# Attentions in pairs of units: scores and transposes of two units at one place, turned four steps behind

## The chip, the cores and the metric

The kernel runs on one core of one Trainium2 chip. The metric is the device time of one execution in microseconds (us). Each kernel is run several times and the median counts.

## What is computed

Two transformer-like blocks of float32 work on 512 tokens of 1024 features, one after the other. Three attentions are in them: in the first block a forgetting attention of 8 heads (causal, with a cumulated gate added to the scores) and a chunk-band attention of 8 heads (with a relative bias), in the second block a block-causal attention of 16 heads whose queries and keys have 64 plain and 32 rotary features. All have the form

```
sc  = einsum('bhqd,bhkd->bhqk', q, k) * scale + bias     # or the mask's NEG
p   = softmax(sc, axis=-1)
out = einsum('bhqk,bhkd->bhqd', p, v)
```

Around them stand dense products: `x @ w_in`, the gates and branches, `w_out`, the two feed-forward layers, and in the second block a GLA and an RWKV-7 recurrence. The changed lines touch the attentions alone.

## The kernel before

All dense products run through `Gemm`. A job is one weight matrix, a sub is one tile of its output (128 features by 512 tokens) with kt steps over the input features. In each step TensorE issues three products of 512 columns, high by high, low by high and high by low (L640 to L642), since each operand is split into two fp32r parts. The weights come by DMA from SP, ScalarE makes their high part (`split_high`, L615) and VectorE their low part (`split_low`, L623). A sub's result is taken out of its bank by an epilogue, in these stages mostly by ScalarE (L1015, L1049).

The attentions are hooks in this stream (`PairAttention`, from L1824). A unit is one head and one block of 128 queries; it sees 128, 256, 384 or 512 keys. Eight units make a pair of heads: units 0 and 1 are the two heads with 128 keys, 2 and 3 those with 256, and so on. Step m of an attention has a place, a number of subs such as 41.6, and every engine does its part of step m when its own stream comes to this place:

- TensorE (`tensor`): the scores of unit m (`scores`, L1880), the transposes of unit m - TURN (`turn`, L1889, one per 128 keys), and for every eighth unit the products of a pair of heads with the values (`multiply`, L1925) of unit m - VALUES.
- VectorE (`vector`): bias and minimum of unit m (`least`, L1970 and L1973; the scores are negated), then the scaling of the exponentials of unit m - 1 by the inverse sum (`scale`, L1979 and L1981).
- ScalarE (`scalar`): the copy of the transposed unit m - TURN out of its bank (`keep_turned`, L1995), then the exponential of unit m with its sum (L2008).

Two banks hold scores, so `scores` of unit m waits until the exponential of unit m - 2 is done. The probabilities lie in RING buffers. TURN is 2 and RING 3 in the first block, TURN 3 and RING 4 in the second. Between two places TensorE does the products of the subs. In the first block the places lie 0.315 subs apart; a sub has eight steps (5.5 us), and the second attention there (`apart=True`) scores the units m and m + 1 together at the place of the even one, while all the rest stays one unit at a place:

```
if m >= 2:
    e.wait_ge(*self.exped.at(m - 1))
```

In the second block (`mla`) the jobs are shorter. `places_over` spreads 16 places evenly over the subs of one quad of heads (kt 6 for qr and qn, 2 for kn), and the last quad takes `LAST_PLACES`: three places in the last sub of qn3, 13 in the first two subs of mix1, which run together, and behind them the steps that finish. mix1 reads the attention's own result; `MixSplit` splits it into act_hi (ScalarE, L2063, L2072) and act_lo (VectorE, L2069, L2076), for the pairs of heads 0 to 5 at SPLIT_STEPS and for the last two straight from the bank.

Of the kernel before, what the change touches and what calls it, by code (L numbers as in the profile page):

```python
# [8 lines left out]
F32 = mybir.dt.float32  # L9
# [7 lines left out]
P = 128  # L17
T = 512
D = 1024
KD = D // P  # L20
NT = T // P
HD = 64
# [15 lines left out]
class Signal:  # L38


    def __init__(self, sem):
        self.sem, self.base = sem, 0
# [705 lines left out]
class Hook:  # L748
# [3 lines left out]
    def tensor(self, e, a, b):  # L752
        return
# [552 lines left out]
class Norm(Hook):  # L1306
# [3 lines left out]
    RING, LATE_SQUARES = T * 4, False  # L1310
# [286 lines left out]
def tile_of(x, at=0):  # L1597
    return lambda k: x[:, at + k, :]
# [227 lines left out]
class PairAttention(Hook):  # L1826
# [5 lines left out]
    GROUPS = ((0, 1, 2, 3),)  # L1832
    LAST_GROUPS = ((0, 1, 2), (3,))

    def __init__(self, core, bank, places, queries, keys, values, out, added, ready, before=None, apart=False, turn=2,
                 split=None):
        self.core, self.UNITS = core, len(places)
        self.PAIRS = self.UNITS // 8
        self.TURN, self.VALUES, self.OUT, self.RING = turn, turn + 1, turn + 2, turn + 1
        last, step = places[-1], places[-1] - places[-2]  # L1840
        self.places = list(places) + [last + step * (n + 1) for n in range(self.OUT + 1)]
        self.queries, self.keys, self.values, self.out, self.added, self.ready = queries, keys, values, out, added, ready
        self.before, self.apart, self.split = before, apart, split
        self.score, self.turned, self.o_bank = bank[0:2], bank[2:4], bank[4:6]
        self.probs, self.probs_T, self.far, self.neg_max, self.sums, self.inverse = core.pair_attention_space
        self.blocks = self.probs_T[:, :, :].rearrange("p r (c q) -> p r c q", q=P)
        units = ("scored", "maxed", "exped", "inverted", "scaled", "turned_p", "ready_p")
        self.scored, self.maxed, self.exped, self.inverted, self.scaled, self.turned_p, self.ready_p = (
            Span(core.sig(f"a_{s}"), self.UNITS) for s in units)
        self.multiplied = Span(core.sig("a_multiplied"), sum(len(self.groups(r)) for r in range(self.PAIRS)))  # L1850
        self.kept = Span(core.sig("a_kept"), self.PAIRS)
        self.steps = range(self.UNITS + self.OUT + 1)
        self.far_units = 0
        self.seen = Span(core.sig("a_far_seen"), sum(self.added(head, keys).shape[1] < keys
                                                     for head, _, keys in map(self.unit, range(self.UNITS))))
# [13 lines left out]

    def scores(self, e, n, units):

        for m in range(n, n + units):
            self.ready(e, m)
            if m >= 2:
                e.wait_ge(*self.exped.at(m - 1))
        for m in range(n, n + units):
            head, i, keys = self.unit(m)
            e.matmul(self.score[m % 2][:, 0:keys], self.queries(head)[:, P * i:P * i + P], self.keys(head)[:, 0:keys],  # L1880
                     start=True, stop=True).then_inc(self.scored.sem, 1)
# [46 lines left out]

    def tensor(self, e, a, b):
        for m in self.steps_in(a, b):  # L1930
            if m < self.UNITS:
                if not self.apart:
                    self.scores(e, m, 1)
                elif m % 2 == 0:
                    self.scores(e, m, 2)
            if 0 <= m - self.TURN < self.UNITS:
                self.turn(e, m - self.TURN)
            if 0 <= m - self.VALUES < self.UNITS:
                self.multiply(e, m - self.VALUES)

# [77 lines left out]
                self.split.scalar_step(e, m)  # L2018


def pair_attention_space(core, ctx, at=None):
    if at is None:
        probs, probs_T = [core.sb(ctx, "probs", [P, 3, T])], core.sb(ctx, "probs_T", [P, NT + 1, T])
    else:
        probs = [core.alias(f"probs{n}", [P, 2, T], F32, at_n) for n, at_n in enumerate(at[0:2])]
        probs_T = core.alias("probs_T", [P, NT + 1, T], F32, at[2])
    core.pair_attention_space = ([tile[:, n, :] for tile in probs for n in range(tile.shape[1])], probs_T,
                                 core.sb(ctx, "far_min", [P, 4]), core.sb(ctx, "neg_max", [P, 4]), core.sb(ctx, "exp_sums", [P, 4]),
                                 core.sb(ctx, "inverse_sums", [P, 4]))
# [2001 lines left out]
def first_attentions(core, ctx, A, scratch, o, o_at, wide, wide_at):  # L4031
# [9 lines left out]
    pair_attention_space(core, ctx)  # L4041
# [50 lines left out]
    fox = PairAttention(core, bank[2:8], [first + 0.25 + 0.315 * n for n in range(32)], lambda head: qs[0:HD + 1, head, :],  # L4092
                    lambda head: ks[0:HD + 1, head, :], values_of(fox_v), tile_of(o), causal, fox_ready)
    chk = PairAttention(core, bank[2:8], [second + 0.25 + 0.315 * n for n in range(32)], head_rows(chk_q), head_rows(chk_k), values_of(chk_v),
                    tile_of(o, 4), near_bias, chk_ready, fox, apart=True)
    g.late = range(first, len(g.subs) - 1)
    g.run(start, relative, forget, fox, chk)
    core.stage_no += 1
# [114 lines left out]
def even_out_to_end(core, ctx, A, o, o_at, out):  # L4213
# [6 lines left out]
    bank = [core.ps(ctx, f"bank{n}", [P, T]) for n in range(8)]  # L4220
# [3 lines left out]
    qs, ks = (core.alias(f"mla_{s}", [P, 2, 4, T], F32, hid_at + n * KD * size) for n, s in enumerate("qk"))  # L4224
# [43 lines left out]
    for quad in range(4):  # L4268
# [5 lines left out]
    split = MixSplit(core, tile_of(o), tile_of(core.AH), tile_of(core.AL), SPLIT_STEPS, core.weights.used.at(J["qn3"].parts[-1].g + 1))  # L4274
# [6 lines left out]
    head, v0 = g.edges["kv", "head"], g.start_of(J["v0"])  # L4281
# [3 lines left out]
                   ready=lambda k, h: J["kv"].epilogue.there(g, g.sub_of(J["kv"], k, 1)))  # L4285
# [5 lines left out]
                  ready=lambda k, h: J["q"].epilogue.there(g, g.sub_of(J["q"], k, 1)))  # L4291
# [29 lines left out]
    def of_quad(tensor):  # L4321
        return lambda head: tensor[0:HD + ROPE, head // 4 % 2, head % 4, :]

    places = []
    for quad in range(4):
        span = [(g.last_sub(J[f"qn{quad}"], 1).n, 4.1)] if quad else []
        if quad < 3:
            rotary, keys, plain = (g.start_of(J[f"{s}{quad + 1}"]) for s in ("qr", "kn", "qn"))
            span += [(rotary, 4.1), (keys, 1.4), (keys + 1, 1.4), (plain, 4.1)]
            places += places_over(span, 16, 2.0)  # L4330
        else:
            places += [span[0][0] + place for place in LAST_PLACES]
    mla = PairAttention(core, bank[2:8], places, of_quad(qs), of_quad(ks),
                        lambda kt, head: v[:, kt, HD * head:HD * head + HD], tile_of(o), causal, ready, turn=3, split=split)
# [8 lines left out]


SPLIT_STEPS = (51, 52, 53, 54, 55, 57)
LAST_PLACES = [0.5, 0.7, 0.9] + [1.03 + 0.11 * n for n in range(13)]


def places_over(span, n, behind):

    total, found = sum(t for _, t in span) - behind, []
    for i in range(n):
        left = behind + (i + 0.5) / n * total
        for sub, t in span:
            if left < t:
                found.append(sub + left / t)
                break
            left -= t
    return found
# [189 lines left out]
```

## Time and profile before

| | |
|---|---|
| median of 3 runs | 2141.05 us (2138.13 to 2141.56) |
| profiled execution | 2137.66 us, of it 2135.9 us span |
| TensorE busy | 2088.7 us, 98% |
| VectorE busy | 1186.4 us, 56% |
| ScalarE busy | 896.2 us, 42% |
| first attention (fox) | 93.2 to 187.6 us |
| second attention (chk) | 196.5 to 288.9 us |
| third attention (mla) | 1588.2 to 1726.4 us |

The busy time is a share of the span in which an engine had an instruction under way. A matmul counts as busy until its modelled end, some 0.16 us after the next may start, so that two starts tell more of TensorE's pace than the busy time does.

### The profile page before, as it was taken

Reading aid. Unit: us, or ns where it says so; the run is one execution under the profiler, and the core shown is the slowest. Engines: PE = TensorE matmul, PEld = TensorE weight load, DVE = VectorE, ACT = ScalarE, POOL = GpSimd, SP = SyncE. Lnnn points to the kernel's source line nnn. Section 1 sums busy time; section 2 is a strip of 40 time slices with the busy share of each in tenths; the row PEclk is TensorE's granted clock in tenths of the full one; section 3 lists DMA queues with packets and bytes.
Section 4 is the critical chain, followed back from the end, with each engine's and each line's share of the span. In section 5 each row is a group of like instructions: output and inputs, shape, how many; then the busy total and the mean of one; then the engine's idle time right before and its main releaser. Section 6 shows DMA issues by size and latency. Waiting matters only on the chain.

```text
span 2135.9 us, 34330 instructions
## 1 busy us (share of the span) xinstructions
PE 2088.7 (98%) x13867; PEld 1746.9 (82%) x13867; DVE 1186.4 (56%) x2035; ACT 896.2 (42%) x1572; POOL 504.9 (24%) x488
## 2 busy tenths in 40 slices
PE   8999999999999999999999999999999899999998
PEld 7877678988888887867878899899876578899887
DVE  5244546454343455557667678486555646576335
ACT  5454552342232335235444244243566634344231
POOL 4000000100000011111336466282431118363000
PEclk9999999999999999999999999999999999999999
DMA  5312223233333323200022333333342113334321
GB/s 171 98 50 70 60 84 105 70 109 94 97 96 98 102 80 88 76 27 2 3 65 82 93 104 100 99 100 110 89 88 65 51 52 91 94 97 141 99 89 60
DMA packets 338377, 178.65 MB, mean 84 GB/s; under 512 B 42246, under 2 KB 329140, under 8 KB 338220
## 3 DMA queue, kind: packets, MB, share of 16 engines
q1 hardware_dynamic: 335932, 170.75, 28.5%
q0 software_dynamic: 2288, 5.70, 0.9%
q8 instruction: 111, 1.82, 0.4%
q14 instruction: 46, 0.38, 0.1%
HBM read 171.61 MB, written 2.11 MB: 81 GB/s over the span
## 4 chain that ended last, share of the span: by engine, by line
PE 42%; DVE 4%; ACT 2%; issue 1%; POOL 1%; DMA 0%; DVEq 0%; ACTq 0%; POOLq 0%
PE bank L640 9%; PE bank L641 9%; PE bank L642 9%; PE bank L879 4%; PE bank L881 4%; PE bank L880 4%; PE bank L1880 1%; PE bank L1925 1%; DVE w_lo L623 1%; ACT w_hi L615 1%; PE bank L1889 1%; POOL x L1529 0%; PE bank L1389 0%; DVE seven_t_lo L980 0%; DVE bank L1973 0%
## 5 line engine op out<-in xcount | busy, mean ns | idle before, releaser
L640 PE MATMUL bank<-act_hi,w_hi 128*128 128x512 f32 (+1 forms) x1552 | 573.7, 370 | 9.5 <-DVE act_lo L1438 2.4
L623 DVE TENSOR_TENSOR w_lo<-w,w_hi 128x1024 fp32r<-128x1024 f32 (+2 forms) x312 | 404.5, 1299 | 308.9 <-ACT w_hi L615 308.6
L642 PE MATMUL bank<-act_hi,w_lo 128*128 128x512 f32 (+1 forms) x1552 | 554.1, 357 | 0.0
L641 PE MATMUL bank<-act_lo,w_hi 128*128 128x512 f32 (+1 forms) x1552 | 553.7, 357 | 0.0
L615 ACT ACTIVATE w_hi<-w 128x1024 fp32r<-128x1024 f32 (+2 forms) x313 | 314.1, 1011 | 294.1 <-PE bank L642 259.5
L640 PEld LDWEIGHTS bank<-act_hi,w_hi 128*128 128x128 f32 x1552 | 293.2, 189 | 63.0 <-issue 16.6
L642 PEld LDWEIGHTS bank<-act_hi,w_lo 128*128 128x128 f32 x1552 | 293.1, 189 | 43.6
L641 PEld LDWEIGHTS bank<-act_lo,w_hi 128*128 128x128 f32 x1552 | 293.7, 189 | 37.3 <-issue 0.7
L640 PE MATMUL bank<-hid_hi,w_hi 128*128 128x512 f32 (+1 forms) x672 | 248.5, 370 | 0.0
L641 PE MATMUL bank<-hid_lo,w_hi 128*128 128x512 f32 (+1 forms) x672 | 247.9, 369 | 0.0
L642 PE MATMUL bank<-hid_hi,w_lo 128*128 128x512 f32 (+1 forms) x672 | 247.9, 369 | 0.0
L1112 DVE SCALAR_TENSOR_TENSOR x<-x,bank 128x512 f32<-128x512 f32 (+1 forms) x116 | 68.5, 592 | 189.0 <-PE bank L642 188.9
L640 PEld LDWEIGHTS bank<-hid_hi,w_hi 128*128 128x128 f32 x672 | 126.6, 188 | 21.7 <-issue 0.2
L642 PEld LDWEIGHTS bank<-hid_hi,w_lo 128*128 128x128 f32 x672 | 126.6, 188 | 21.3
L641 PEld LDWEIGHTS bank<-hid_lo,w_hi 128*128 128x128 f32 x672 | 126.6, 188 | 21.2
L1438 POOL TENSOR_TENSOR act_lo<-x,act_hi 128x256 fp32r<-128x256 f32 x32 | 25.8, 805 | 352.5 <-ACT act_hi L1486 350.5
L879 PE MATMUL bank<-seven_t_hi,w_hi 128*128 128x256 f32 x384 | 108.1, 282 | 0.0
L880 PE MATMUL bank<-seven_t_lo,w_hi 128*128 128x256 f32 x384 | 107.9, 281 | 0.0
L881 PE MATMUL bank<-seven_t_hi,w_lo 128*128 128x256 f32 x384 | 107.6, 280 | 0.0
L1438 POOL TENSOR_TENSOR act_lo<-norm_y,act_hi 128x256 fp32r<-128x256 f32 x8 | 6.2, 774 | 373.8 <-ACT act_hi L1486 373.8
L1166 ACT ACTIVATE hid_hi<-tmp_y 128x512 fp32r<-128x512 f32 (+1 forms) x48 | 28.6, 597 | 153.0 <-DVE tmp_y L1181 90.1
L1995 ACT ACTIVATE probs_T<-bank 128x128 f32<-128x128 f32 (+3 forms) x128 | 55.9, 437 | 83.3 <-PE bank L1889 67.0
(554 smaller groups left out, 3546.2 us busy)
## 6 DMA issues: line engine op xcount, KB each, us to landing
w<-in_ffn_w_gate_up SPq DMA_DIRECT2D x76, 512.0 KB, 4.0
w<-in_w_in SPq DMA_DIRECT2D x41, 512.0 KB, 3.8
w<-in_w_up SPq DMA_DIRECT2D x32, 512.0 KB, 4.1
w<-in_w_down SPq DMA_DIRECT2D x32, 512.0 KB, 3.7
w<-in_ffn_w_down SPq DMA_DIRECT2D x32, 512.0 KB, 4.1
w<-in_even_w_in SPq DMA_DIRECT2D x27, 512.0 KB, 3.9
w<-in_ffn_w_down SPq DMA_DIRECT2D x16, 384.0 KB, 3.4
seven_w<-in_ffn_w_gate_up SPq DMA_DIRECT2D x24, 256.0 KB, 3.3
```

The source lines that it names most:

```text
L615: last = e.activation(self.split_of(part)[0][:, at], src, ACT.Copy)
L623: last = e.tensor_tensor(w_lo[:, at], src, w_hi[:, at].bitcast(F32), ALU.subtract)
L640: e.matmul(s.acc, *first, start=(k == 0), stop=False)
L641: e.matmul(s.acc, *second, start=False, stop=False)
L642: last = e.matmul(s.acc, *third, start=False, stop=(k == kt - 1))
L879: e.matmul(acc, w_hi[:, cols], high, start=k == 0, stop=False)
L880: e.matmul(acc, w_hi[:, cols], low, start=False, stop=False)
L881: last = e.matmul(acc, w_lo[:, cols], high, start=False, stop=k == 3)
L1112: e.scalar_tensor_tensor(out=x, in0=x, scalar=self.alpha, in1=s.acc, op0=ALU.mult, op1=ALU.add)\
L1166: e.activation(self.high(i)[:, s.cols], self.y[:, i % 2, s.cols], ACT.Copy).then_inc(g.act.sem, 1)
L1438: e.tensor_tensor(self.low(k)[:, self.spans[h]], self.out(h, k), self.high(k)[:, self.spans[h]].bitcast(F32), ALU.subtract).then_inc(lo.se ...
L1995: e.activation(self.kept_blocks(n), turned, ACT.Copy).then_inc(self.ready_p.sem, 1)
```

## The change

Both units of a pair now stand at one place on all engines. `places` lists each place twice (0.63 subs apart in the first block, eight different places for 16 units in `mla`). At the even step TensorE scores units m and m + 1, then turns units m - 4 and m - 3; the products with the values come at VALUES = 5. VectorE and ScalarE still go unit by unit, but both steps of a pair follow each other without any work of the subs between them. RING is 4 everywhere; the fourth buffer of the first two attentions is an alias in the last tile of `o`. The options `apart` and `turn` are gone. LAST_PLACES has eight places for pairs.

```diff
{DIFF}```

What moves, on TensorE in the third attention, at the scores with 128 and 256 keys (mla_k and mla_q are keys and queries, kv_hi and act_hi the input of the sub, ident and probs a transpose). Before:

```order
L1880 MATMUL bank_3<-mla_k_11174,mla_q_11173 128x128
L1889 MATMUL bank_3<-ident,probs_3_11181 128x128 x3
L640 MATMUL bank_3<-kv_hi_11175,w_hi_3 128x512
L641 MATMUL bank_3<-kv_lo_11176,w_hi_3 128x512
L642 MATMUL bank_3<-kv_hi_11175,w_lo_3 128x512
L1880 MATMUL bank_3<-mla_k_11174,mla_q_11173 128x128
L1889 MATMUL bank_3<-ident,probs_3_11182 128x128 x4
L640 MATMUL bank_3<-kv_hi_11175,w_hi_3 128x512
L641 MATMUL bank_3<-kv_lo_11176,w_hi_3 128x512
L642 MATMUL bank_3<-kv_hi_11175,w_lo_3 128x512
L1880 MATMUL bank_3<-mla_k_11174,mla_q_11173 128x256
```

After, at the same pair of heads:

```order
L1880 MATMUL bank_3<-mla_k_11173,mla_q_11172 128x128 x2
L1889 MATMUL bank_3<-ident,probs_3_11180 128x128 x6
L640 MATMUL bank_3<-kv_hi_11174,w_hi_3 128x512
L641 MATMUL bank_3<-kv_lo_11175,w_hi_3 128x512
L642 MATMUL bank_3<-kv_hi_11174,w_lo_3 128x512
L640 MATMUL bank_3<-kv_hi_11174,w_hi_3 128x512
L641 MATMUL bank_3<-kv_lo_11175,w_hi_3 128x512
L642 MATMUL bank_3<-kv_hi_11174,w_lo_3 128x512
L640 MATMUL bank_3<-kv_hi_11174,w_hi_3 128x512
L641 MATMUL bank_3<-kv_lo_11175,w_hi_3 128x512
L642 MATMUL bank_3<-kv_hi_11174,w_lo_3 128x512
L1880 MATMUL bank_3<-mla_k_11173,mla_q_11172 128x256 x2
```

Where two units with 128 keys stood three products apart and three more came before the next scores, both are scored together, six transposes follow, and nine products come before the next scores. Behind most other pairs it is six.

On ScalarE at about this place, before (probs_T is the copy of a transposed unit, probs and exp_sums the exponential, mla_qr and mla_k epilogues of subs, w_hi a weight split):

```order
L1015 ACTIVATE mla_qr_11179<-bank_3 128x512
L615 ACTIVATE w_hi_3<-w_2_0 128x1024
L1995 ACTIVATE probs_T_11183<-bank_3 128x384
L2008 ACTIVATE probs_3_11181,exp_sums<-bank_3,neg_max 128x128
L1049 ACTIVATE mla_k_11174<-bank_3 64x512 x2
L1995 ACTIVATE probs_T_11183<-bank_3 128x4x128
L2008 ACTIVATE probs_3_11181,exp_sums<-bank_3,neg_max 128x128
L1995 ACTIVATE probs_T_11183<-bank_3 128x512
L2008 ACTIVATE probs_3_11182,exp_sums<-bank_3,neg_max 128x256
L1049 ACTIVATE mla_k_11174<-bank_3 64x512 x2
```

After:

```order
L1015 ACTIVATE mla_qr_11178<-bank_3 128x512
L615 ACTIVATE w_hi_3<-w_2_0 128x1024
L1993 ACTIVATE probs_T_11182<-bank_3 128x3x128
L2006 ACTIVATE probs_3_11180,exp_sums<-bank_3,neg_max 128x128
L1993 ACTIVATE probs_T_11182<-bank_3 128x384
L2006 ACTIVATE probs_3_11180,exp_sums<-bank_3,neg_max 128x128
L1049 ACTIVATE mla_k_11173<-bank_3 64x512 x4
L1993 ACTIVATE probs_T_11182<-bank_3 128x4x128
L2006 ACTIVATE probs_3_11181,exp_sums<-bank_3,neg_max 128x256
L1993 ACTIVATE probs_T_11182<-bank_3 128x512
L2006 ACTIVATE probs_3_11181,exp_sums<-bank_3,neg_max 128x256
```

The epilogues of two subs, four instructions, now stand together behind both exponentials; before, two stood between them.

At the end of the third attention on TensorE, before:

```order
L1880 MATMUL bank_3<-mla_k_11174,mla_q_11173 128x512
L1889 MATMUL bank_3<-ident,probs_3_11182 128x128 x2
L640 MATMUL bank_3<-act_hi,w_hi_3 128x512
L641 MATMUL bank_3<-act_lo,w_hi_3 128x512
L642 MATMUL bank_3<-act_hi,w_lo_3 128x512
L640 MATMUL bank_3<-act_hi,w_hi_3 128x512
L641 MATMUL bank_3<-act_lo,w_hi_3 128x512
L642 MATMUL bank_3<-act_hi,w_lo_3 128x512
L1880 MATMUL bank_3<-mla_k_11174,mla_q_11173 128x512
L1889 MATMUL bank_3<-ident,probs_3_11181 128x128 x6
L640 MATMUL bank_3<-act_hi,w_hi_3 128x512
L641 MATMUL bank_3<-act_lo,w_hi_3 128x512
```

After:

```order
L1880 MATMUL bank_3<-mla_k_11173,mla_q_11172 128x512 x2
L1889 MATMUL bank_3<-ident,probs_3_11181 128x128 x4
L1889 MATMUL bank_3<-ident,probs_3_11180 128x128 x6
L640 MATMUL bank_3<-act_hi,w_hi_3 128x512
L641 MATMUL bank_3<-act_lo,w_hi_3 128x512
L642 MATMUL bank_3<-act_hi,w_lo_3 128x512
L640 MATMUL bank_3<-act_hi,w_hi_3 128x512
L641 MATMUL bank_3<-act_lo,w_hi_3 128x512
L642 MATMUL bank_3<-act_hi,w_lo_3 128x512
L1889 MATMUL bank_3<-ident,probs_3_11181 128x128 x8
```

The scores with 512 keys and the transposes of four units stand in one row. The last products with the values keep their distance to what stands before them, but their place moves from 2.79 subs (before the products of step k = 7 of mix1, which reads their own result) to 2.63 (before those of step k = 6).

## Rows read from the trace of the kernel before

**Rows 1.** Windows of the first and the third attention: span, then busy us of each engine, clock.
```profile
92.90:188.00 95.10, 95.08 (x464) 70.33 (x463) 44.39 (x141) 49.39 (x117) 0.00 (x0) 1.00 0.18 50
...
1588.00:1727.90 139.90, 130.41 (x660) 88.69 (x660) 82.11 (x282) 90.95 (x240) 25.16 (x54) 1.00 0.21 55
```

**Rows 2.** TensorE in order of time, first attention: start us, us, instruction.
```profile
98.80 0.40 PE L642 MATMUL bank<-act_hi,w_lo 128*128 128x512 f32 x1
99.03 0.60 PE L1880 MATMUL bank<-fox_k,fox_q 65*128 65x256 f32 x2
99.47 0.27 PE L1889 MATMUL bank<-ident,probs 128*128 128x128 f32 x1
...
99.81 0.40 PE L641 MATMUL bank<-act_lo,w_hi 128*128 128x512 f32 x1
```

**Rows 3.** Waits of TensorE, 195 to 300 us: total us, times, longest.
```profile
PE bank L1880 <- ACT probs L2008: 0.6, 2, 0.4
```

**Rows 4.** The same, 1550 to 1760 us.
```profile
PE bank L1880 <- ACT probs L2008: 6.6, 10, 1.8
```

**Rows 5.** TensorE, third attention: its first scores.
```profile
1588.24 0.46 PE L1880 MATMUL bank<-mla_k,mla_q 96*128 96x128 f32 x2 [0.70 <-DMA mla_q<-mla_qr]
```

**Rows 6.** TensorE, third attention: products with the values of one pair of heads.
```profile
1709.88 2.37 PE L1925 MATMUL bank<-probs_T,mla_v 128*64 128x512 f32 x16 [0.16 <-ACT probs_T L1995]
1712.18 0.50 PE L640 MATMUL bank<-act_hi,w_hi 128*128 128x512 f32 x1
```

**Rows 7.** TensorE, third attention: its last instructions and the product after them.
```profile
1725.34 1.09 PE L1925 MATMUL bank<-probs_T,mla_v 128*64 128x128 f32 x16
1727.85 0.50 PE L640 MATMUL bank<-act_hi,w_hi 128*128 128x512 f32 x1 [1.42 <-DVE act_lo L2076]
```

**Rows 8.** TensorE around the unit scored at 1670.55 us.
```profile
1668.25 0.39 PE L1880 MATMUL bank<-mla_k,mla_q 96*128 96x128 f32 x2
...
1669.38 0.40 PE L642 MATMUL bank<-kv_hi,w_lo 128*128 128x512 f32 x1
1670.55 0.70 PE L1880 MATMUL bank<-mla_k,mla_q 96*128 96x256 f32 x2 [0.77 <-ACT probs L2008]
```

**Rows 9.** VectorE at the same place.
```profile
1668.51 1.23 DVE L623 TENSOR_TENSOR w_lo<-w,w_hi 128x1024 fp32r<-128x1024 f32 x1 [1.73 <-ACT w_hi L615]
1669.65 0.29 DVE L1973 CUSTOM_DVE_ANT_0 bank<-bank,wide_mask 128x128 f32<-128x128 f32 x1
```

**Rows 10.** ScalarE at the same place and in the units after it.
```profile
1667.42 1.06 ACT L615 ACTIVATE w_hi<-w 128x1024 fp32r<-128x1024 f32 x1
...
1670.04 0.37 ACT L2008 ACTIVATE probs<-bank,neg_max 128x128 f32<-128x128 f32 x1 [1.18 <-DVE neg_max L1973]
...
1670.39 1.19 ACT L1049 ACTIVATE mla_k<-bank 64x512 f32<-64x512 f32 x2
1671.61 0.60 ACT L1995 ACTIVATE probs_T<-bank 128x512 f32<-128x512 f32 x1
1672.10 0.36 ACT L2008 ACTIVATE probs<-bank,neg_max 128x128 f32<-128x128 f32 x1
1672.35 0.20 ACT L2008 ACTIVATION_READ_ACCUMULATOR probs<-bank,neg_max 128x1 f32 x1
1672.44 0.60 ACT L1995 ACTIVATE probs_T<-bank 128x512 f32<-128x512 f32 x1
1672.92 0.49 ACT L2008 ACTIVATE probs<-bank,neg_max 128x256 f32<-128x256 f32 x1
```

**Rows 11.** All engines, 1701.67 to 1704.55 us, beside the last weights (some rows).
```profile
1701.67 0.62 ACT L2063 ACTIVATE act_hi<-o 128x512 fp32r<-128x512 f32 x1
...
1702.32 0.69 DVE L2069 TENSOR_TENSOR act_lo<-o,act_hi 128x512 fp32r<-128x512 f32 x1 [0.88 <-ACT act_hi L2063]
...
1703.71 0.69 ACT L2008 ACTIVATE probs<-bank,neg_max 128x512 f32<-128x512 f32 x1 [1.04 <-DVE neg_max L1973]
...
1704.55 0.49 PE L1880 MATMUL bank<-mla_k,mla_q 96*128 96x128 f32 x2 [1.84 <-ACT probs L2008]
```

More of the change, by code:

```diff
@@ L1833, with __init__ @@
     LAST_GROUPS = ((0, 1, 2), (3,))
-    def __init__(self, core, bank, places, queries, keys, values, out, added, ready, before=None, apart=False, turn=2,
-                 split=None):
+    TURN, VALUES, OUT, RING = 4, 5, 6, 4
+    def __init__(self, core, bank, places, queries, keys, values, out, added, ready, before=None, split=None):
         self.core, self.UNITS = core, len(places)
         self.PAIRS = self.UNITS // 8
-        self.TURN, self.VALUES, self.OUT, self.RING = turn, turn + 1, turn + 2, turn + 1
-        last, step = places[-1], places[-1] - places[-2]
-        self.places = list(places) + [last + step * (n + 1) for n in range(self.OUT + 1)]
+        last, step = places[-1], places[-1] - places[-3]
+        self.places = list(places) + [last + step * (n // 2 + 1) for n in range(self.OUT + 1)]
         self.queries, self.keys, self.values, self.out, self.added, self.ready = queries, keys, values, out, added, ready
-        self.before, self.apart, self.split = before, apart, split
+        self.before, self.split = before, split
         self.score, self.turned, self.o_bank = bank[0:2], bank[2:4], bank[4:6]
@@ L1868, in pair_ending, with scores @@
         return r if rest == 0 and 0 <= r < self.PAIRS else None
-    def scores(self, e, n, units):
-        for m in range(n, n + units):
+    def scores(self, e, n):
+        for m in (n, n + 1):
             self.ready(e, m)
@@ L1877, in scores @@
                 e.wait_ge(*self.exped.at(m - 1))
-        for m in range(n, n + units):
+        for m in (n, n + 1):
             head, i, keys = self.unit(m)
@@ L1930, in tensor @@
         for m in self.steps_in(a, b):
[L1931 to L1936, printed above, removed]
+            if m % 2 == 0 and m < self.UNITS:
+                self.scores(e, m)
+            if m % 2 == 0 and 0 <= m - self.TURN < self.UNITS:
                 self.turn(e, m - self.TURN)
+                self.turn(e, m - self.TURN + 1)
             if 0 <= m - self.VALUES < self.UNITS:
@@ L2018, in scalar, with pair_attention_space @@
                 self.split.scalar_step(e, m)
-def pair_attention_space(core, ctx, at=None):
+def pair_attention_space(core, ctx, at=None, last_at=None):
     if at is None:
-        probs, probs_T = [core.sb(ctx, "probs", [P, 3, T])], core.sb(ctx, "probs_T", [P, NT + 1, T])
+        probs, probs_T = [core.sb(ctx, "probs", [P, 3, T]), core.alias("probs_last", [P, 1, T], F32, last_at)], core.sb(ctx, "probs_T", [P, NT + 1, T])
     else:
@@ L4040, in first_attentions @@
     core.ahead = tuple(core.alias(f"ahead_{s}", [P, KD * P], F32R, ahead_at + n * KD * P * 4) for n, s in enumerate(("hi", "lo")))
-    pair_attention_space(core, ctx)
+    pair_attention_space(core, ctx, last_at=o_at + 7 * T * 4)
     core.causal_mask = core.sb(ctx, "causal_mask", [P, T], BF16)
@@ L4091, in first_attentions @@
     first, second = g.start_of(J["chk_q"]), g.start_of(J["gates"])
-    fox = PairAttention(core, bank[2:8], [first + 0.25 + 0.315 * n for n in range(32)], lambda head: qs[0:HD + 1, head, :],
+    fox = PairAttention(core, bank[2:8], [first + 0.25 + 0.63 * (n // 2) for n in range(32)], lambda head: qs[0:HD + 1, head, :],
                     lambda head: ks[0:HD + 1, head, :], values_of(fox_v), tile_of(o), causal, fox_ready)
-    chk = PairAttention(core, bank[2:8], [second + 0.25 + 0.315 * n for n in range(32)], head_rows(chk_q), head_rows(chk_k), values_of(chk_v),
-                    tile_of(o, 4), near_bias, chk_ready, fox, apart=True)
+    chk = PairAttention(core, bank[2:8], [second + 0.25 + 0.63 * (n // 2) for n in range(32)], head_rows(chk_q), head_rows(chk_k), values_of(chk_v),
+                    tile_of(o, 4), near_bias, chk_ready, fox)
     g.late = range(first, len(g.subs) - 1)
@@ L4329, in even_out_to_end @@
             span += [(rotary, 4.1), (keys, 1.4), (keys + 1, 1.4), (plain, 4.1)]
-            places += places_over(span, 16, 2.0)
+            places += [place for place in places_over(span, 8, 2.0) for _ in range(2)]
         else:
-            places += [span[0][0] + place for place in LAST_PLACES]
+            places += [span[0][0] + place for place in LAST_PLACES for _ in range(2)]
     mla = PairAttention(core, bank[2:8], places, of_quad(qs), of_quad(ks),
-                        lambda kt, head: v[:, kt, HD * head:HD * head + HD], tile_of(o), causal, ready, turn=3, split=split)
+                        lambda kt, head: v[:, kt, HD * head:HD * head + HD], tile_of(o), causal, ready, split=split)
     split.attention = mla
@@ L4345 @@
 SPLIT_STEPS = (51, 52, 53, 54, 55, 57)
-LAST_PLACES = [0.5, 0.7, 0.9] + [1.03 + 0.11 * n for n in range(13)]
+LAST_PLACES = [0.45, 0.8] + [1.03 + 0.2 * n for n in range(6)]
 def places_over(span, n, behind):
```

## The prediction

> **What bounds the kernel now.** I read the windows first. TensorE is busy in 95.08 of 95.10 us of the first attention, and the granted clock is 1.00 (2.4 GHz) in both windows [rows 1]: there only a shorter stream of matmuls can gain anything. In the third attention it is busy in 130.41 of 139.90 us, while VectorE works 82.11 us and ScalarE 90.95 us, far more than in the first (44.39 and 49.39) [rows 1]. So the change can gain or lose mainly in these 140 us.
>
> Then the timelines, for the price of each step. In the first attention a product (L642) starts at 98.80 and the score of a unit with 256 keys at 99.03, so a 512-column product takes 0.229 us; the score takes 99.47 - 99.03 = 0.43 (two instructions, so 2 x keys / 1.2 ns), and from 99.47 to 99.81 pass 0.34 for one transpose and one product, which leaves 0.107 for a transpose of 128 columns [rows 2]. From 98.80 to 99.81 pass 1.01 us, and two products, the score and the transpose make 0.458 + 0.427 + 0.107 = 0.99: **stepping into attention work and out of it costs 0.02 us** [rows 2]. The second attention waits 0.6 us in all for exponentials [rows 3], the third 6.6 us by the waits view [rows 4]. That view counts a wait only after the modelled end of the matmul before it, so it is short, and I count by starts instead. From the first score at 1588.24 to the end of the last product with the values, 1725.34 + 1.09 = 1726.43, are 138.2 us [rows 5, 7]. In the program stand between them 231 products (52.9 us), 64 scores (16 each of 0.213, 0.427, 0.64 and 0.853: 34.1), 160 transposes (17.3), and eight pairs of heads' products with the values (1712.18 - 1709.88 = 2.30 each, some 18.6 with the last one's split form) [rows 6]. That is 122.9 us, so 15.3 are lost, and another 1.4 behind the last of them, where VectorE still splits the result [rows 7]. Of these 16.7 us, 56 entries at 0.02 are 1.1, and the eight products with the values lose an estimated 0.15 each at their edges (1.2; a bound from the 2.30, of which 2 x 1280 / 1.2 ns are 2.13). **14.4 us are true waits**, 7.2 of them in the last two pairs of heads.
>
> The Trainium skill ("TensorE: Matmul & The Clock Gate", Back-to-back issue gap) gives N / 2.4 + 2.5 ns, 216 ns for 512 columns. The rows say 229 ns for this fp32r stream of loads and products, and they decide; by the page the 231 products would be 3.1 us less, and the waits 17.5 us instead of 14.4, which would leave that much more for the change to win.
>
> **Transitions.** The attentions enter attention work 35, 34 and 56 times before, and 19, 19 and 33 times in the changed order. At 0.02 us that is -0.3, -0.3 and -0.5 us. The number of matmuls is the same, and so are all steps of VectorE and ScalarE. No DMA is moved. The fourth probs buffer of the first two attentions lies in a tile that is written only at their end, so I cost it at nothing; what would show it is a wait of POOL or a copy to o.
>
> **First and second attention.** A pair has 15 products (3.4 us) plus transposes until the next pair. What must be done in this time, on ScalarE: copy of the first unit's transposes, exp, copy, exp. A copy of 512 columns takes 0.49 (1671.61 to 1672.10), an exp of 128 takes 0.34 and its accumulator is read at 0.45 (1672.10, 1672.55) and one of 512 takes 0.69 plus 0.1 [rows 10, 11]; in between I interpolate: copies 0.18, 0.28, 0.38, 0.49; exps 0.34, 0.46, 0.57, 0.69. The longest chain is that of a 256-key pair: first four transposes and their drain 0.59, then 0.49 + 0.46 + 0.49 + 0.56, in all 2.6 us, against 0.86 + 3.4. Even with a weight split (1.06) in front it fits: **no waits**. Present waits go: -0.6 in the second [rows 3], since there the second unit's exp now stands 3.4 us ahead of the next scores and not half of that. Bounds: 0 (the wait comes back as a late minimum) and -1.
>
> **Third attention.** The same chain stands against six products (1.37 us), not fifteen. Before, the scores of unit m needed the exp of m-2, with one unit's scores in between; now both scores of a pair need both exps of the pair before. With 128 keys: 0.48 + 0.38 + 0.34 + 0.38 + 0.45 = 2.03 against 0.65 + 1.37 = 2.02, no wait, but 0.7 where only three products follow (once). With 256: 2.59 against 2.23, **0.36**. With 512: 0.38 + 0.28 + 0.69 + 0.28 + 0.78 = 2.41 against 0.43 + 1.37 = 1.80, **0.6**. With 384 keys the 2.30 us with the values cover everything. In the first six pairs of heads that makes 0.7 + 5 x 0.36 + 3 x 0.6 = 4.3 us. What else stands in the queues adds to it: the start (now 0.70 for the DMA and the exp table) 0.9; the first 384-key pair, which has no values behind it and needs two minima one after the other, 0.9; the copies of keys and queries (1.22 us for two) [rows 10], of which four now stand in a row behind a 128-key pair, 3 x 0.4; and the wait that now ends at 1670.55. There TensorE is ready at 1669.61 (1669.38 + 0.23) and scores at 1670.55 [rows 8], because ScalarE began a weight split at 1667.42, VectorE's half of it ran from 1668.51 for 1.23, and only then came the minimum at 1669.65 and the exp at 1670.04 [rows 9, 10]. The weights stand at the same point of the queues in the changed kernel, so I keep 1.0. Sum 8.3, where 7.2 are lost now.
>
> **The last two pairs of heads.** Here act_hi, act_lo, minimum and exp stand in line: 1701.67, 1702.32, 0.61 later the minimum, exp at 1703.71, scores at 1704.55 after 1.84 idle [rows 11]. The queues of VectorE and ScalarE have the same order there in both kernels. Walking through the changed order place by place with the durations above gives waits of 0.1, 1.0, 1.1, 2.3, 0.3, 1.6 and 0.3: 6.7 us. The last 1.42 us [rows 7] fall away, since the last values now stand ahead of the products of k = 6, 1.4 us of cover; that is in the 6.7. Now it is 7.2.
>
> **Sum.** Third attention: 8.3 + 6.7 - 14.4 = +0.6, and -0.5 for the transitions; first -0.3; second -0.3 - 0.6. In all -1.1 us. The profiled execution took 2137.66 us (2135.9 of span and 1.8 around it), 3.4 below the median of the runs shown, 2141.05. So 2136.6 there, and **2140.0** as a median. Bounds: the third attention's waits can at best all go (-14.4) and at worst each of the 16 places with few products pays the whole second unit.
>
> **Rivals.** *The waits go.* For it: turning four behind, a transpose never waits for a scale, and a hold-up of one unit is spread over two; the waits that I sum are small against the walk's error. Against: turning costs TensorE nothing today. If half of 14.4 goes, -7.2 - 1.7 gives 2132.
>
> *The second exp binds (slower).* One mechanism: in the third attention the scores of a pair wait for the copy and the exp of a second unit, 0.72 us with 128 keys, 0.95 with 256, 0.97 with 512. At 5, 7 and 4 places with at most six products this is 3.6 + 6.7 + 3.9 = 14.2 us. It decides as soon as ScalarE has no slack left there; it works 90.95 of 139.90 us [rows 1], and I have counted 0.36 and 0.6 of it. If half is paid on top of today's waits, +7.1 - 1.7 gives 2146.5. For it: 1670.04, where the exp came 1.18 us late through VectorE [rows 10], would then hold two units. Against: each wait also lets both engines catch up.
>
> **Numbers.** A measurement tells 0.2%, 4.3 us, from nothing: faster is below 2136.8, slower above 2145.3. Forecast, with a range of its own of 2137 to 2144: 0.60. Waits go, 2132: 0.24. Second exp binds, 2146.5: 0.16. The range takes most of both: 2132 to 2147. Faster 0.24, same 0.60, slower 0.16.
>
> **What would show it.** Right: TensorE's idle time before the scores in the third attention stays between 5 and 9 us in the waits view, the waits now stand before scores of 256-key and 512-key pairs, none before transposes, and the 1.42 us behind the last values is gone. The first attention is 0.3 us shorter by starts. Wrong: waits on exponentials in the first two attentions, or a span of the third attention that differs from 138.2 us by more than 4.

## The result, and the profile after

The changed kernel takes 2146.94 us in the median (2145.01 to 2148.29, 6 runs) and the one before 2140.14 us (2136.09 to 2141.56, 6 runs): a ratio of 1.0038, 95% interval 1.0028 to 1.0048. By the ratio it is slower by 8 us (the two medians alone lie 6.8 us apart), where I had forecast 1.1 us less. The profiled executions have spans of 2144.7 and 2135.9 us, 8.8 us apart.

The windows of the three attentions, in the columns of [rows 1] (the third window runs from the first scores to the first product behind the last values):

```profile
92.90:196.00 103.10, 103.08 (x499) 76.93 (x498) 48.34 (x144) 48.48 (x121) 0.00 (x0) 1.00 0.22 60
196.00:289.50 93.50, 93.50 (x469) 65.96 (x470) 46.54 (x156) 46.04 (x117) 0.00 (x0) 1.00 0.21 53
1586.40:1735.20 148.80, 131.55 (x653) 88.54 (x654) 82.83 (x281) 87.00 (x238) 25.00 (x54) 0.99 0.20 52
```

TensorE's waits from 90 to 300 us of the kernel after:

```profile
PE bank L640 <- PEq L4488: 0.9, 1, 0.9
```

and from 1550 to 1770 us, beside [rows 4]:

```profile
PE bank L1880 <- ACT probs L2006: 15.7, 17, 3.0
...
PE bank L1889 <- ACT probs_T L1993: 0.8, 2, 0.4
```

The second attention's 0.6 us of waits [rows 3] are gone. In the third the waits before scores rose from 6.6 us, 10 times [rows 4], to 15.7 us, 17 times. TensorE's busy time there is nearly that of before, 131.55 against 130.41 us, in 148.80 us and not 139.90 [rows 1].

The first scores of the third attention and its end on TensorE, beside [rows 5] and [rows 7]:

```profile
1586.53 0.68 PE L1880 MATMUL bank<-mla_k,mla_q 96*128 96x128 f32 x4 [0.94 <-DMA mla_q<-mla_qr]
```

```profile
1734.18 1.09 PE L1925 MATMUL bank<-probs_T,mla_v 128*64 128x128 f32 x16
1735.20 0.50 PE L640 MATMUL bank<-act_hi,w_hi 128*128 128x512 f32 x1
```

The first scores start at 1586.53, where they started at 1588.24: **the first two attentions gained 1.7 us**. From there to the product behind the last values pass 148.7 us (139.6 before, 1588.24 to 1727.85), and six products of 0.229 us that were done by then before are still to come (1.4). **The third attention lost 10.5 us**: 6.3 up to the first scores of the seventh pair of heads (1690.03, before 1686.17), 4.2 behind them, the products that are still to come counted in. Minus 1.7, plus 9.1, plus 1.4 is 8.8, the whole difference of the spans.

What a pair's place looks like. TensorE, then ScalarE, at the 256-key and 384-key pairs of the third pair of heads (L1993 copies a transposed unit, L2006 is the exponential):

```profile
1619.92 1.10 PE L1880 MATMUL bank<-mla_k,mla_q 96*128 96x256 f32 x4 [0.37 <-ACT probs L2006]
1620.86 1.04 PE L1889 MATMUL bank<-ident,probs 128*128 128x128 f32 x8
...
1622.90 0.39 PE L642 MATMUL bank<-act_hi,w_lo 128*128 128x512 f32 x1
1623.63 1.53 PE L1880 MATMUL bank<-mla_k,mla_q 96*128 96x384 f32 x4 [0.34 <-ACT probs L2006]
```

```profile
1621.49 0.60 ACT L1993 ACTIVATE probs_T<-bank 128x512 f32<-128x512 f32 x1 [0.64 <-PE bank L1889]
1621.99 0.47 ACT L2006 ACTIVATE probs<-bank,neg_max 128x256 f32<-128x256 f32 x1
1622.34 0.20 ACT L2006 ACTIVATION_READ_ACCUMULATOR probs<-bank,neg_max 128x1 f32 x1
1622.44 0.60 ACT L1993 ACTIVATE probs_T<-bank 128x512 f32<-128x512 f32 x1
1622.91 0.48 ACT L2006 ACTIVATE probs<-bank,neg_max 128x256 f32<-128x256 f32 x1
1623.27 0.22 ACT L2006 ACTIVATION_READ_ACCUMULATOR probs<-bank,neg_max 128x1 f32 x1
```

Behind the transposes at 1620.86 ScalarE does copy, exp, copy, exp. The accumulator of the second is read at 1623.27 + 0.22 = 1623.49, and both scores start at 1623.63. TensorE was ready at 1622.90 + 0.23 = 1623.13, so it waits 0.50 us. The first exponential's accumulator was read by 1622.54: a score that needed it alone would have found it done.

The worst place, in the first two subs of mix1, TensorE and ScalarE:

```profile
1696.97 1.53 PE L1880 MATMUL bank<-mla_k,mla_q 96*128 96x384 f32 x4 [0.77 <-ACT probs L2006]
1698.33 0.38 PE L1889 MATMUL bank<-ident,probs 128*128 128x128 f32 x2
1698.64 2.37 PE L1925 MATMUL bank<-probs_T,mla_v 128*64 128x512 f32 x16
1704.03 3.45 PE L1880 MATMUL bank<-mla_k,mla_q 96*128 96x512 f32 x4 [3.01 <-ACT probs L2006]
1707.28 0.84 PE L1889 MATMUL bank<-ident,probs 128*128 128x128 f32 x4
```

```profile
1698.70 0.58 ACT L2006 ACTIVATE probs<-bank,neg_max 128x384 f32<-128x384 f32 x1 [0.29 <-PE bank L1889]
...
1701.13 0.28 ACT L1993 ACTIVATE probs_T<-bank 128x128 f32<-128x128 f32 x1 [1.75 <-PE bank L1925]
1701.30 0.62 ACT L2061 ACTIVATE act_hi<-o 128x512 fp32r<-128x512 f32 x1
1701.82 0.27 ACT L1993 ACTIVATE probs_T<-bank 128x128 f32<-128x128 f32 x1
1703.21 0.58 ACT L2006 ACTIVATE probs<-bank,neg_max 128x384 f32<-128x384 f32 x1 [1.13 <-DVE neg_max L1971]
```

and VectorE (L2067 is act_lo, L1971 the minimum):

```profile
1701.95 0.69 DVE L2067 TENSOR_TENSOR act_lo<-o,act_hi 128x512 fp32r<-128x512 f32 x1 [2.94 <-ACT act_hi L2061]
1702.56 0.56 DVE L1971 CUSTOM_DVE_ANT_0 bank<-bank,wide_mask 128x384 f32<-128x384 f32 x1
```

Between the 384-key scores with their values and the 512-key scores stand no products. The copy at 1701.13 must not overwrite blocks that the values' products still read, which end at 1698.64 + 2.37 = 1701.01. Behind this copy in ScalarE's queue stands act_hi (1701.30). VectorE's act_lo waits for act_hi (1701.95), the minimum of the second 384-key unit stands behind act_lo (1702.56), and the second exponential waits for this minimum and starts at 1703.21. The scores start at 1704.03, 3.0 us after the values. So the guard of the copy sets off the chain of act_hi, act_lo, minimum and exponential that [rows 11] show in the kernel before.

And these four scores last from 1704.03 to 1707.28, 3.25 us, where 1.71 is their price. The granted clock is the third number from the end of a window's row:

```profile
1698.00:1704.00 6.00, 3.02 (x20) 1.34 (x18) 2.97 (x11) 2.83 (x9) 0.00 (x0) 1.00 0.03 8
1705.00:1706.00 1.00, 1.00 (x2) 0.39 (x2) 0.31 (x2) 0.00 (x0) 0.00 (x0) 0.50 0.00 0
```

At 1705 to 1707 us it is 0.50 (1.2 GHz), behind a stretch in which TensorE had been busy 3.02 of 6 us. That costs 1.5 us, and the kernel before has no such stretch in this attention (1.00 [rows 1]). The Trainium skill ("TensorE: Matmul & The Clock Gate", Part 1) describes a clock that is halved behind idle stretches, and the trace agrees here: 0.50 behind 3.0 us without work.

### The profile page after: what moved, and what is told of

The parts are those of the page before. It is cut to its first block, busy times and chain, and to the rows that moved or that the text cites. A ratio compares the mean times of both kernels' runs of the same rounds, so it can differ in the third digit from the quotient of the medians.

```text
span 2144.7 us, 34369 instructions
## 1 busy us (share of the span) xinstructions
PE 2090.7 (97%) x13867; PEld 1749.0 (82%) x13867; DVE 1188.5 (55%) x2035; ACT 887.1 (41%) x1572; POOL 504.6 (24%) x488
## 4 chain that ended last, share of the span: by engine, by line
PE 41%; DVE 3%; ACT 2%; issue 2%; POOL 1%; DMA 1%; DVEq 0%; ACTq 0%; POOLq 0%
PE bank L640 8%; PE bank L642 8%; PE bank L641 8%; PE bank L879 4%; PE bank L881 4%; PE bank L880 4%; PE bank L1880 2%; PE bank L1925 1%; ACT probs L2006 1%; PE bank L1889 1%; ACT w_hi L615 1%; DVE w_lo L623 1%; POOL x L1529 0%; PE bank L1389 0%; DMA w<-in_ffn_w_gate_up 0%
## 5 line engine op out<-in xcount | busy, mean ns | idle before, releaser
L640 PE MATMUL bank<-act_hi,w_hi 128*128 128x512 f32 (+1 forms) x1552 | 570.2, 367 | 7.2 <-DVE act_lo L1438 2.4
L623 DVE TENSOR_TENSOR w_lo<-w,w_hi 128x1024 fp32r<-128x1024 f32 (+2 forms) x312 | 403.9, 1297 | 303.1 <-ACT w_hi L615 302.7
L642 PE MATMUL bank<-act_hi,w_lo 128*128 128x512 f32 (+1 forms) x1552 | 553.9, 357 | 0.0
L641 PE MATMUL bank<-act_lo,w_hi 128*128 128x512 f32 (+1 forms) x1552 | 553.7, 357 | 0.0
L615 ACT ACTIVATE w_hi<-w 128x1024 fp32r<-128x1024 f32 (+2 forms) x313 | 314.5, 1013 | 291.5 <-PE bank L642 252.9
L640 PEld LDWEIGHTS bank<-act_hi,w_hi 128*128 128x128 f32 x1552 | 293.1, 189 | 61.3 <-issue 15.3
L642 PEld LDWEIGHTS bank<-act_hi,w_lo 128*128 128x128 f32 x1552 | 293.1, 189 | 43.3
L641 PEld LDWEIGHTS bank<-act_lo,w_hi 128*128 128x128 f32 x1552 | 293.6, 189 | 38.9 <-issue 0.7
L640 PE MATMUL bank<-hid_hi,w_hi 128*128 128x512 f32 (+1 forms) x672 | 248.5, 370 | 0.0
L641 PE MATMUL bank<-hid_lo,w_hi 128*128 128x512 f32 (+1 forms) x672 | 247.9, 369 | 0.0
L642 PE MATMUL bank<-hid_hi,w_lo 128*128 128x512 f32 (+1 forms) x672 | 247.9, 369 | 0.0
L640 PEld LDWEIGHTS bank<-hid_hi,w_hi 128*128 128x128 f32 x672 | 126.6, 188 | 21.7 <-issue 0.2
L641 PEld LDWEIGHTS bank<-hid_lo,w_hi 128*128 128x128 f32 x672 | 126.7, 188 | 21.2
L642 PEld LDWEIGHTS bank<-hid_hi,w_lo 128*128 128x128 f32 x672 | 126.7, 188 | 21.2
L1993 ACT ACTIVATE probs_T<-bank 128x128 f32<-128x128 f32 (+3 forms) x128 | 53.9, 436 | 102.9 <-PE bank L1889 82.1
```

The source lines that it names most:

```text
L615: last = e.activation(self.split_of(part)[0][:, at], src, ACT.Copy)
L623: last = e.tensor_tensor(w_lo[:, at], src, w_hi[:, at].bitcast(F32), ALU.subtract)
L640: e.matmul(s.acc, *first, start=(k == 0), stop=False)
L641: e.matmul(s.acc, *second, start=False, stop=False)
L642: last = e.matmul(s.acc, *third, start=False, stop=(k == kt - 1))
L1993: e.activation(self.kept_blocks(n), turned, ACT.Copy).then_inc(self.ready_p.sem, 1)
```

## The experiments

Ratios are to the kernel before, run on the same chip; a ratio of 0.001 is 2.1 us. Two kernels that ran on different chips are compared by their ratios.

**Where it is lost.** The third attention put back:

```diff
-            places += [place for place in places_over(span, 8, 2.0) for _ in range(2)]
+            places += places_over(span, 16, 2.0)
...
-    mla = PairAttention(
+    mla = UnitAttention(
```

(`UnitAttention` is the class of the kernel before, with turn=3 and its LAST_PLACES.)

> The changed kernel with the third attention left as before (unit by unit, turning three behind, its old places). If all of the loss is in the third attention, this kernel is as fast as the one before or up to 1.5 us faster (ratio 0.9993 to 1.0), and the waits of the third attention are the 14.4 us of before. If the pairing also costs something in the first two (their waits show none) it is 1 to 3 us slower.

Measured: ratio 0.9991 (0.9983 to 1.0), median 2136.21 us, span 2134.4. Waits of the third attention (the added class shifts the lines):

```profile
PE bank L2074 <- ACT probs L2202: 6.7, 10, 1.8
```

They are those of before. So the third carries all of the loss. The gain of the first two, 1.9 us by the ratio, has an interval that just reaches nothing; the starts confirm it: the third attention's first scores stand at 1586.75 here, at 1588.24 before.

**The paired wait.** In the changed kernel one loop takes the waits of both units ahead of both scores. Taken apart, each score waits for its own exponential:

```diff
         for m in (n, n + 1):
             self.ready(e, m)
             if m >= 2:
                 e.wait_ge(*self.exped.at(m - 1))
-        for m in (n, n + 1):
             head, i, keys = self.unit(m)
```

> The changed kernel, each of the two scores waits for its own exponential alone, where the first now waits for both. Theory A (the second exponential of the pair before is what both scores wait for): the first score (0.2 to 0.85 us) slips into the wait at each of some 20 places that wait now, 20 x 0.3 to 0.6, so 5 to 9 us gained, back to the kernel before. Rival B (the first exponential is as late, since both stand behind the copies): under 2 us.

Measured: ratio 1.0003 (0.9994 to 1.0012), median 2138.54. Against 1.0038 this gives back 7.5 us, by an edit that leaves the order of TensorE's instructions as it is. By the two intervals it is 3.4 to 11 us; the profiled spans, 2144.7 and 2135.8 us, lie 8.9 apart. The waits:

```profile
PE bank L1879 <- ACT probs L2005: 6.0, 10, 1.9
```

The place shown above, in this kernel, and the product behind its last values:

```profile
1617.35 1.15 PE L1879 MATMUL bank<-mla_k,mla_q 96*128 96x256 f32 x4
...
1620.38 0.39 PE L642 MATMUL bank<-act_hi,w_lo 128*128 128x512 f32 x1
1620.61 1.45 PE L1879 MATMUL bank<-mla_k,mla_q 96*128 96x384 f32 x4
```

```profile
1726.18 0.50 PE L640 MATMUL bank<-act_hi,w_hi 128*128 128x512 f32 x1
```

The 384-key scores follow the product without a gap (1620.38 to 1620.61). The first score takes the time that the second exponential needs. The product behind the last values starts 9.0 us earlier than in the changed kernel (1735.20). Theory A holds.

What it does not give back is the clock. In the last two pairs of heads it falls here too, behind a wait of 1.86 us:

```profile
1697.91 1.25 PE L1879 MATMUL bank<-mla_k,mla_q 96*128 96x512 f32 x2 [1.86 <-ACT probs L2005]
1698.95 1.06 PE L1888 MATMUL bank<-ident,probs 128*128 128x128 f32 x4
...
1702.29 0.39 PE L1879 MATMUL bank<-mla_k,mla_q 96*128 96x128 f32 x2
```

```profile
1699.00:1702.00 3.00, 3.00 (x11) 2.52 (x10) 1.98 (x7) 1.84 (x5) 0.00 (x0) 0.50 0.00 0
```

From 1698.95 to 1702.29 pass 3.34 us for four transposes and six products, whose price is 1.80: 1.5 us are lost to the clock. From the first scores to the product behind the last values this kernel's third attention is, with the six products, 1.3 us longer than that of before.

**Paired scores in the kernel before.** Its option `apart` scores two units at once. That puts the common wait there and also moves the second unit's scores forward to the place of the first; nothing else moves:

```diff
-                        ..., causal, ready, turn=3, split=split)
+                        ..., causal, ready, apart=True, turn=3, split=split)
```

> The kernel before, with one thing changed: the third attention's scores are computed two at once behind the exponentials of both units before (apart=True), all places, the distance of three steps and the other engines' orders as before. If the paired wait is the cause of the loss it loses here too, 5 to 12 us (ratio 1.002 to 1.006), more than the changed kernel since the second unit's copy and exponential stand half a place later. If the cause is the pairing of the other engines' steps or the distance of four, it stays within 2 us of the kernel before.

Measured: ratio 1.017 (1.0156 to 1.0184), median 2172.02, a loss of 36 us and three times the most expected. Waits, and the third attention's window:

```profile
PE bank L1880 <- ACT probs L2008: 30.5, 19, 3.2
```

```profile
1586.00:1762.00 176.00, 142.43 (x659) 94.27 (x659) 82.71 (x283) 90.22 (x240) 25.12 (x54) 0.93 0.17 44
```

The direction is as expected, the size is not: with unit-by-unit places ScalarE does the second unit's exponential behind the copy of the transposes of the second place, which TensorE reaches only after more products. The mean granted clock is 0.93, so part of the 36 us is the halved clock. Pairing the scores costs here what putting the other engines' steps at the same place makes bearable. How much of the 36 us is the common wait and how much the earlier place of the second unit's scores is not shown: no run had paired scores with single waits in this order.

**The distance of four.** Single waits, but turning two behind:

```diff
-    TURN, VALUES, OUT, RING = 4, 5, 6, 4
+    TURN, VALUES, OUT, RING = 2, 3, 4, 4
```

> The changed kernel with single waits, turning two steps behind and not four (values three, output four). If the distance of four is needed once the steps stand in pairs, the transposes of the pair wait for its minima, exponentials and scales, which stand at the same places: 1 to 2 us at each of 64/2 places of the third attention and waits before transposes in the first two, 20 us or more slower. If four is only cautious, within 3 us of single waits alone.

Measured: ratio 1.0209 (1.0194 to 1.0225), median 2182.28. Waits before the transposes, first two attentions and third:

```profile
PE bank L1888 <- DVE probs L1978: 8.6, 12, 1.1
PE bank L1888 <- DVE probs_last L1978: 7.3, 14, 1.0
```

```profile
PE bank L1888 <- DVE probs L1978: 21.8, 29, 2.6
```

```profile
1662.61 0.66 PE L1888 MATMUL bank<-ident,probs 128*128 128x128 f32 x4 [1.62 <-DVE probs L1978]
```

Against single waits alone (1.0003) this is 44 us slower. With pairs the distance is needed. At the row shown the scores of the next pair are done, and the transposes of the second unit wait for its scale, which VectorE starts at 1662.07, behind the first minimum of the next pair (1661.65). In the kernel before, the first two attentions turned two behind without such waits.

**The end of the third attention.** Spread places, so that six products stand between any two pairs:

```diff
-LAST_PLACES = [0.45, 0.8] + [1.03 + 0.2 * n for n in range(6)]
+LAST_PLACES = [0.45, 0.8, 1.03, 1.28, 1.53, 1.78, 2.03, 2.2]
```

> The changed kernel, LAST_PLACES spread so that six products stand between any two pairs. Theory A (no products stand between the 384-key pair's values and the 512-key scores, while the second exponential waits for the copies behind those values): the 3.0 us wait before the 512-key scores goes to about 1.6, 1 to 2 us gained on the changed kernel. Rival B (act_hi, act_lo, minimum and exponential in line set the pace of the tail anyway): the wait moves to the next place, under 0.5 us gained.

Measured: ratio 1.0029 (1.002 to 1.0038), median 2144.2. Waits:

```profile
PE bank L1880 <- ACT probs L2006: 16.0, 19, 2.4
```

```profile
1704.55 1.96 PE L1880 MATMUL bank<-mla_k,mla_q 96*128 96x512 f32 x4 [1.42 <-ACT probs L2006]
1710.68 0.57 PE L1880 MATMUL bank<-mla_k,mla_q 96*128 96x128 f32 x3 [2.37 <-ACT probs L2006]
```

```profile
1586.00:1740.00 154.00, 136.31 (x681) 93.12 (x682) 87.71 (x287) 90.31 (x242) 26.55 (x55) 1.00 0.20 52
```

The wait before the 512-key scores fell from 3.0 to 1.4 us, as A says, but the waits moved to the places behind it, as B says: their sum in this view is 16.0 us (15.7 in the changed kernel). The span fell by 2.2 us all the same. In this kernel there is no stretch at 0.50 (1.5 us in the changed one), and the waits before transposes (0.8 us) are gone. So what the spread places gain is the clock more than the wait. The intervals of the two kernels overlap, so the gain is not shown by the times.

**Values ahead of the scores**, at the 384-key place:

```diff
+            if m % 2 == 0 and 1 <= m - self.TURN < self.UNITS and m < self.UNITS:
+                self.multiply(e, m - self.VALUES)
             if m % 2 == 0 and m < self.UNITS:
                 self.scores(e, m)
...
-            if 0 <= m - self.VALUES < self.UNITS:
+            if m >= self.UNITS and 0 <= m - self.VALUES < self.UNITS:
                 self.multiply(e, m - self.VALUES)
```

> The changed kernel, at the 384-key pair the products with the values (2.3 us) stand ahead of the two scores, not behind the transposes. Theory A (the scores wait for a chain of two exponentials that 2.3 us of ready work could cover, and the copies behind the 384-key scores wait for these products): the waits before the 384-key scores (0.6 to 1.2 us, 8 times) go, and the wait of 3.0 us at the end shrinks by 1 to 2, but the pair has 2.3 us less behind it; sum 4 to 8 us gained on the changed kernel. Rival B (ScalarE has no slack, the waits only move to the 512-key scores): within 2 us of the changed kernel.

Measured: ratio 1.0036 (1.0022 to 1.005), median 2145.21. Waits:

```profile
PE bank L1880 <- ACT probs L2008: 11.8, 14, 3.5
```

The waits before scores fell by 3.9 us in this view, and the median by nothing that the runs can tell. The view is of the fastest of the five runs (2142.63 us), so it tells less of the median here than elsewhere. New waits stand before the values (1.8 us), and the wait before the 512-key scores, whose cover has been taken, is the longest of all (3.5 us). By the median rival B holds: here moved work paid back what it saved.

**Single waits and spread places.**

> Each score waits for its own exponential, as in the run that did this alone, and LAST_PLACES is spread so that six products stand between any two pairs. Theory (the two causes add: the paired wait, and the missing products between the last values and the 512-key scores): 1 to 3 us faster than the run with single waits alone, which was 1.0003 of the kernel before, so 0.9988 to 1.0. If the tail's pace is set by the conversions of the result, it stays at 1.0003.

Measured: ratio 0.9992 (0.9983 to 1.0001), median 2135.0; as expected, and 0.0011 (2.4 us) below single waits alone, though the intervals of the two overlap. The granted clock has no stretch at 0.50 in this third attention, and single waits alone lost 1.5 us by such a stretch.

**ScalarE: both exponentials ahead of both copies**, at every place (with single waits):

```diff
-            late = 0 < n < self.UNITS and n % 8 == 0
+            late = 0 < n - n % 2 and m < self.UNITS and (True)
...
-            if late:
+            if late and n % 2:
+                self.keep_turned(e, n - 1)
                 self.keep_turned(e, n)
```

> Each score waits for its own exponential, and ScalarE does both exponentials of a pair ahead of both copies of transposed units. Theory A (the copies, 0.28 to 0.49 us each, stand in the chain from scores to scores): the waits before scores in the third attention fall from 6.0 us in the waits view to 2 to 4, 2 to 5 us faster than single waits alone. Rival B (VectorE's minima are what the exponentials wait for): under 1 us.

Measured: ratio 1.0031 (1.002 to 1.0042), median 2143.45: 6 us slower than single waits alone, a miss of both theories. Waits of TensorE, and of ScalarE from 1610 to 1680 us:

```profile
PE bank L1879 <- ACT probs L2005: 7.2, 8, 2.2
PE bank L1888 <- ACT probs_T L1992: 1.9, 1, 1.9
```

```profile
ACT probs L2005 <- PE bank L1888: 13.6, 8, 3.0
```

The exponential of a second unit fills a probs buffer that the second transpose must have emptied, so it waits for TensorE with the copies idle behind it (13.6 us in this stretch), and in the last part the transposes wait for copies. With single waits alone the exponentials wait 4.9 us for transposes in the same stretch. There the copies, which wait in their place, come first. The clock adds to it: in the last two pairs of heads it is 0.50 in two stretches (1712 to 1715 and 1722 to 1725 us) and not in one.

**The same only where it matters**, at the 384-key place, whose copies wait for the values (`n % 8 < 2` in place of `True`), with single waits and spread places:

> Three changes on the changed kernel: single waits, spread LAST_PLACES, and at the 384-key pair (the first units of a pair of heads being copied) both exponentials ahead of both copies, which wait for the values' products. Theory: the second exponential there no longer waits for the 2.3 us of values, so it is 0.5 to 2 us faster than single waits with spread places, and 2 to 5 us faster than the kernel before (0.9977 to 0.999).

Measured: ratio 0.9987 (0.9978 to 0.9995), median 2133.63, the fastest kernel of the study, 2.8 us faster than the one before. That it is faster than single waits with spread places (0.9992) is not shown: the intervals overlap. It too has a stretch at 0.50 (1702 to 1705 us), behind a wait of 2.0 us. Waits:

```profile
PE bank L1879 <- ACT probs L2005: 4.6, 8, 2.0
```

**And with the paired wait put back into it:**

> The combined kernel (spread LAST_PLACES, both exponentials ahead of both copies at the 384-key pair) with the paired wait of the changed kernel put back. If the paired wait costs the same with a mended tail, this is 5 to 8 us slower than the combined kernel (ratio to the kernel before 1.001 to 1.0025); if most of its cost lay in the tail, 2 to 4 us.

Measured: ratio 1.0012 (1.0003 to 1.0021), median 2140.36. So the paired wait costs 0.0025, 5.3 us, with a mended end, and 7.5 us in the changed kernel. Against the kernel with spread places alone (1.0029) the order of the copies at the one place is worth 0.0017, 3.6 us, with intervals that overlap by a hair. Both comparisons are across chips.

## Why the prediction was wrong

**Bounds and prices** were right: the third attention is where it was decided, and the price of a product, a score, a transpose and a transition stood. **Transitions and the first two attentions**: -1.2 forecast, -1.7 by the first scores of the third; right, and confirmed by the run that paired only these. A sign of being wrong that I had named came true: from the first score to the end of the last values are 148.7 us, 10.5 more than 138.2, and the waits before scores are 15.7 us, not 5 to 9.

**Third attention, first six pairs of heads.** The step was "with 256: 2.59 against 2.23, 0.36". The mechanism was right, the term was sized too small. Measured at 1620.86: 2.77 us from the first transpose to the next scores, so a wait of 0.50 and not 0.36. The durations stood; missing was what lies between engines, above all 0.14 us from the accumulator's read (1623.49) to the scores (1623.63). I had left such hops out of every chain. They are the smaller part of the miss. Before the 384-key scores of these six pairs of heads stand 4.1 us in all by starts, where 5 x 0.36 is 1.8: 0.35 to 0.51 four times, and 1.1 twice, at the two places where four copies of keys in a row (2.4 us) come ahead of both transposed units; I had 0.4 for such a row. Before the 256-key scores stand 2.6 us in four places, where I had 0.7 once and 1.0 for the weight split. In all, 13 us of waits stand here by starts (the sum over its places of the time beyond scores, transposes, values and products), where I had 8.3 and the kernel before some 7.

**The last two pairs of heads.** The step "walking through the changed order place by place gives 6.7 us" failed. The sequence loses 12 us there by the same count, 1.5 of them by the clock; the longest of the walk's waits was 2.3, the longest measured are 3.0 and 2.4. Two things were missing. The prediction gives only the walk's sums, so what follows of its inside is my account of it. The walk took the copy of a new pair's first unit as ready once it was transposed; it also waits until the values' products of the pair before have read the old blocks, and in the changed order these come behind the 384-key scores. In the kernel before they came ahead of them. ScalarE's wait for these products over the third attention is now

```profile
ACT probs_T L1993 <- PE bank L1925: 11.9, 7, 1.8
```

where it was

```profile
ACT probs_T L1995 <- PE bank L1925: 7.0, 7, 1.4
```

and act_hi, act_lo, the minimum and the second exponential stand behind it, at the one place without products. And the clock fell behind the 3.0 us wait, 1.5 us that the sum had no term for. With single waits it falls too, so this loss is not the paired wait's. With spread places it does not fall, with or without single waits, but it falls again when the order of the copies is changed as well.

**Rivals.** "The second exp binds" named the mechanism, priced it at +5.4 us for the sum and gave it 0.16. It was the outcome: 7.5 of the 8 us go with the paired wait, and at the place shown the scores wait for the second exponential's sum when the first's had been there for 1.1 us. Its own argument for half of 14.2 us, 7.1, was near. What I held against it, that each wait lets both engines catch up, is true of throughput but not of a chain: ScalarE works 87.00 of 148.80 us and is still waited for. "The waits go" was wrong: turning four behind frees a chain that TensorE was not waiting for, and the run with two behind shows that its worth is only to make the pairing possible.

## What to carry to other kernels

When two steps that wait are merged into one place, put each wait directly ahead of the instruction that needs it: the first of the two is cover for the second, and a common wait ahead of both takes this cover away (7.5 us here). Count each chain between engines with its hops, and with every semaphore that an instruction in it waits for, also those that guard a buffer against being overwritten too early. In an in-order queue everything behind such a guard is late (act_hi and the exponential behind the copy at 1701.13). Moving the guarded step behind what is urgent is worth trying at that place alone: there it was part of the fastest kernel, at every place it cost 6 us.

## What was not expected of the hardware

The granted clock fell to 1.2 GHz behind one wait of 3.0 us in a stretch where TensorE had been busy half of the time; four 512-key score instructions then took 3.25 us and not 1.71. In the run with paired scores and unit-by-unit places the mean granted clock of the third attention was 0.93. So waits here cost more than their own length. The length of one wait does not tell whether it happens: the clock fell behind a wait of 1.86 us (single waits alone) and of 2.03 us (the fastest kernel), and not behind 2.37 us (spread places) or 2.17 us (single waits and spread places). What does decide it is not shown. The step from ScalarE's accumulator read to TensorE's next matmul took 0.14 us.
